# Pooling branch of a two-layer mixer: its group map and scale folded into the branch weights on chip

## What was changed

The pool product and its scaled copy leave the attention stage. VectorE writes the means straight into `brBC`. At the end of the attention steps VectorE multiplies the pool weights, kept in float32 and now transposed by the host, by the pool scale into the block-diagonal `wpool_bf`. For each output chunk c of the gate stage TensorE multiplies them into the pool rows of the branch weights (two 128x128x128 matmuls, `fold_unit`), ScalarE copies the 128x256 result to bf16 in `wfold` (a part of `rx`), and the pool branch product takes its weights from there. The first fold stands ahead of the first gate product, each other one a tile and a half ahead of its use. The projections `p2` rotate over three banks in place of two. The counter `turn` moves with the folds and with the rotation over three.

```diff
-        items.append(("pool", s // 4, s % 4))
     return items
 
 
-COST = {"v": 4, "k": 8, "q": 8, "p2": 8, "cum": 1, "pool": 1}
+COST = {"v": 4, "k": 8, "q": 8, "p2": 8, "cum": 1}
 
 
 def fill_plan():
...
+        wpool_f = sb("wpool_f", [128, 4, 64], F32)
         wpool_bf = sb("wpool_bf", [128, 4, 128], BF16)
         eps_t = sb("eps_t", [128, 1], F32)
         cT_sb = sb("cT_sb", [128, KD], F32)
...
         xr = sb("xr", [128, 2, TT], F32)
         ry = sb("ry", [128, 2, TT], F32)
         rx = sb("rx", [128, 2, TT], F32)
+        wfold = rx[:, 1, 0:256].bitcast(BF16).rearrange("p (c i n) -> p c i n", c=2, i=2)
         sqy = sb("sqy", [128, 3, TT], BF16)
         sqx = sb("sqx", [128, KD, TT], BF16)
         ps = [st.enter_context(nc.psum_tensor("ps%d" % i, [128, TT], F32)) for i in range(8)]
...
-            def pool_unit(l, c, t):
-                out, full = open_bank(("pool", l, c, t), 7)
-                if (l, c, t) == (0, 0, 0):
-                    for i in range(8):
-                        e.wait_ge(wpool_in[i].sem, wpool_in[i][0])
-                e.wait_ge(mean_ready.sem, mean_ready[l, c, t])
-                e.matmul(out[:], lhsT=wpool_bf[:, l * 2 + c, :], rhs=pbf[t % 2], start=True, stop=True).then_inc(full, 1)
-                yield
+            def fold_unit(l, c):
+                s = ring_slot(("p4", l, c))
+                out, full = next_bank(("fold", l, c), 8)
+                e.wait_ge(wpool_ready.sem, wpool_ready[l])
+                for i in range(2):
+                    mm = e.matmul(out[:, i * 128:(i + 1) * 128], lhsT=wpool_bf[:, l * 2 + i, :],
+                                  rhs=k8(s)[:, 4 + i, 384:512], start=True, stop=True)
+                mm.then_inc(full, 1)
 
             def filling(l):
 
                 def pick3(key):
                     turn[0] = (turn[0] + 1) % 3
-                    return open_bank(key, 5 + turn[0])
-                def pick2(key):
-                    turn[0] = 1 - turn[0] % 2
                     return open_bank(key, 5 + turn[0])
 
                 for part in range(3):
...
                         elif what in ("k", "q"):
                             yield from qk_unit(l, what, t, item[2], pick3)
                         elif what == "p2":
-                            yield from p2_unit(l, t, item[2], item[3], pick2)
-                        elif what == "pool":
-                            yield from pool_unit(l, t, item[2])
+                            yield from p2_unit(l, t, item[2], item[3], pick3)
 
             def logits(l, n):
                 g, h, j = STEPS[n]
...
                     else:
                         e.wait_ge(*banks.released(("o", l, t, 7)))
                 if c == 0 and b == 1:
-                    e.wait_ge(*banks.released(("pool", l, 1, t)))
+                    e.wait_ge(mean_ready.sem, mean_ready[l, 1, t])
                     e.wait_ge(*banks.released(("p2", l, 1, t, 3)))
+                if b == 1 and t == 0:
+                    e.wait_ge(*banks.released(("fold", l, c)))
                 k0, k1 = BR_RANGE[b]
                 for k in range(k0, k1):
                     src = qT[:, t, k, :] if k < 4 else brBC[:, t, k - 4, :]
-                    mm = e.matmul(out[:], lhsT=k8(s)[:, k, 384:512], rhs=src, start=k == k0, stop=k == k1 - 1)
+                    w = wfold[:, c % 2, k - 4, :] if b == 1 else k8(s)[:, k, 384:512]
+                    mm = e.matmul(out[:], lhsT=w, rhs=src, start=k == k0, stop=k == k1 - 1)
                 mm.then_inc(full, 1)
 
             def gates(l):
+                fold_unit(l, 0)
                 for c in range(KD):
                     for t in range(NT if c < KD - 1 else 2):
                         for b in range(3):
                             gate(l, c, t, b, 8)
+                        if t == 2:
+                            fold_unit(l, c + 1)
 
             def out_unit(l, t, c):
                 s = ring_slot(("p5", l, c // 4))
...
                         e.wait_ge(xr_ready.sem, xr_ready[nl, "p1", t + 2, KD - 1])
+                        if t == 1:
+                            e.wait_ge(*banks.filled(("b", nl, KD - 1, NT - 1, 1)))
                     elif nl > 0:
                         e.wait_ge(xr_ready.sem, xr_ready[nl - 1, "f1", t + 2, KD - 1])
                 if (nl, what, t) == (0, "p1", 0):
...
-            def pooled(l, c, t):
-                key = ("pool", l, c, t)
+            def folded(l, c):
+                key = ("fold", l, c)
+                if c == 0:
+                    e.wait_ge(att_ready.sem, att_ready[l, 1, 3])
                 e.wait_ge(*banks.filled(key))
-                e.activation(out=brBC[:, t, c, :], in_=ps[banks.at(key)][:], func=AF.Identity,
-                             scale=vec_sb[:, l, V_PSCALE + c:V_PSCALE + c + 1]).then_inc(banks.release(key), 1)
+                e.activation(out=wfold[:, c % 2, :, :].rearrange("p i n -> p (i n)"), in_=ps[banks.at(key)][:, 0:256],
+                             func=AF.Copy).then_inc(banks.release(key), 1)
 
             def attention(l):
                 heads = {n + 2 + LAG: i for i, n in HEAD_END.items()}
...
                             softplus(l, item[1])
                         elif item[0] == "p2":
                             conv_pool(l, *item[1:])
-                        elif item[0] == "pool":
-                            pooled(l, *item[1:])
                     if n in heads and heads[n] < 16:
                         take_sums(l, heads[n] // 8, heads[n] % 8)
 
...
 
             def gates(l):
                 silu_c(l + 1)
+                folded(l, 0)
                 for c in range(KD):
                     for t in range(NT if c < KD - 1 else 2):
                         for b in range(3):
                             gate(l, c, t, b)
+                        if t == 2:
+                            folded(l, c + 1)
 
             def out_unit(l, t, c):
                 if c % 2 == 1:
...
-                pu, pb = pus[:, s % 2, 16:528], pbf[t % 2]
+                pu, pb = pus[:, s % 2, 16:528], brBC[:, t, c, :]
                 invw = cons_sb[:, CON_INVW + c:CON_INVW + c + 1]
                 invc = cons_sb[:, CON_INVC + c * 16:CON_INVC + (c + 1) * 16]
                 lo, hi = slice(0, 64), slice(64, 128)
-                if s >= 2:
-                    p, q = divmod(s - 2, 4)
-                    e.wait_ge(*banks.filled(("pool", l, p, q)))
                 if (l, s) == (0, 0):
                     e.wait_ge(cons_in.sem, cons_in[0])
                 e.wait_ge(win_ready.sem, win_ready[l, c, t])
...
                                         op=ALU.subtract).then_inc(
                             mean_ready.sem, mean_ready.mark((l, c, t)))
 
+            def pool_weights(l):
+                if l == 0:
+                    for i in range(8):
+                        e.wait_ge(wpool_in[i].sem, wpool_in[i][0])
+                e.wait_ge(vec_in[l].sem, vec_in[l][0])
+                e.wait_ge(wzero_ready.sem, wzero_ready[0])
+                for g in range(4):
+                    c, r0 = g // 2, g % 2 * 64
+                    e.tensor_scalar(out=wpool_bf[r0:r0 + 64, l * 2 + c, r0:r0 + 64],
+                                    in0=wpool_f[r0:r0 + 64, l * 2 + c, :],
+                                    scalar1=vec_sb[r0:r0 + 64, l, V_PSCALE + c:V_PSCALE + c + 1], scalar2=None,
+                                    op0=ALU.mult).then_inc(wpool_ready.sem, wpool_ready.mark(l))
             def attention(l):
                 heads = {n + LAG + (3 if i < 16 else 1): i for i, n in HEAD_END.items()}
                 for n in range(len(STEPS) + LAG + 4):
                     if n < KD:
                         multiply(l, "p1", 3, n)
+                    if n == len(STEPS):
+                        pool_weights(l)
                     for item in ENDS[n] if n < len(STEPS) else ():
                         what = item[0]
                         if what == "v":
...
-                    e.dma_start(out=wpool_bf[r0:r0 + 64, l * 2 + g // 2, r0:r0 + 64], in_=w_pool_d[l, g]).then_inc(
+                    e.dma_start(out=wpool_f[r0:r0 + 64, l * 2 + g // 2, :], in_=w_pool_d[l, g]).then_inc(
                         wpool_in[l * 4 + g].sem, wpool_in[l * 4 + g].mark(0, 16))
             for l in range(DEPTH):
                 attention(l)
...
-                e.wait_ge(*banks.filled(("pool", l, 1, 3)))
...
-        "w_pool": np.ascontiguousarray(w_pool, np.float32),
+        "w_pool": np.ascontiguousarray(np.asarray(w_pool, np.float32).transpose(0, 1, 3, 2)),
```

More of the change, by code:

```diff
@@ L342, in build_nc @@
         w2s = view(Y, 8 * K1 + 4112, 2112, F32)
-        pbf0 = view(Y, 8 * K1 + 4112 + 2112, 1024, BF16)
         gsl = view(Y, 0, 8 * K1, F32).rearrange("p (i t) -> p i t", i=4)
@@ L351, in build_nc @@
         w1s = view(X, 4224, 2112, F32)
-        pbf1 = view(X, 6336, 1024, BF16)
-        pbf = (pbf0, pbf1)
         qT = view(M, 0, 16 * K1, BF16).rearrange("p (t c n) -> p t c n", t=NT, c=4)
@@ L472, in build_nc @@
```

(3 more changed lines are left out.)

## The program it belongs to

```python
D_MODEL = 1024; BATCH = 8; SEQ = 2048; DEPTH = 2      # A: 512 channels, B (pool): 256, C (conv): 256

def pool_mixer(u, w_pool, pool_scale):
    b, s, _ = u.shape
    uf = u.astype(jnp.float32)
    cs = jnp.cumsum(uf, axis=1)
    groups = []
    for g, w in enumerate((2, 4, 8, 16)):
        sl = slice(g * 64, (g + 1) * 64)
        cs_g = cs[..., sl]
        lagged = jnp.pad(cs_g, ((0, 0), (w, 0), (0, 0)))[:, :s]
        count = jnp.minimum(jnp.arange(1, s + 1, dtype=jnp.float32), float(w))
        groups.append((cs_g - lagged) / count[None, :, None] - uf[..., sl])
    p = jnp.stack(groups, axis=2).astype(u.dtype)
    y = jnp.einsum('bsgc,gcd->bsgd', p, w_pool).reshape(b, s, 256)
    return y * pool_scale

def hybrid_layer(x, c, ...):
    h = rmsnorm(x, g_mix_pre) * (1.0 + scale_m[:, None]) + shift_m[:, None]
    z = h @ w_in                                    # 5640 columns
    q, k, v, fl, pu, ch, cb, cc, gl = jnp.split(z, cuts, axis=-1)
    br_a = forgetting_attention(q, k, v, fl + b_f)  # 8 heads x 64, causal
    br_b = pool_mixer(pu, w_pool, pool_scale)
    br_c = short_conv(ch, cb, cc, conv_w)
    gates = jax.nn.sigmoid(gl).reshape(b, s, 3, d)
    merged = gates[:, :, 0] * (br_a @ wa) + gates[:, :, 1] * (br_b @ wb) + gates[:, :, 2] * (br_c @ wc)
    x = x + gate_m[:, None] * rmsnorm(merged @ w_out, g_mix_post)
    h2 = rmsnorm(x, g_ff_pre) * (1.0 + scale_f[:, None]) + shift_f[:, None]
    return x + gate_f[:, None] * rmsnorm(jnp.square(jax.nn.relu(h2 @ w_ff1)) @ w_ff2, g_ff_post)
```

## The kernel as it stood

| | |
|---|---|
| Measured time, median of 3 | 2095.9 us |
| Span of the profiled execution, slowest core | 2094.2 us |
| TensorE matmuls busy | 2010.2 us (96%) |
| VectorE busy | 1158.8 us (55%) |
| ScalarE busy | 1045.8 us (50%) |
| GpSimd busy | 248.0 us (12%) |
| Chain that ended last | TensorE 86%, VectorE 4%, ScalarE 3% |
| Attention, 200 to 250 us, busy of 50 us | TensorE 49.69, ScalarE 48.05, VectorE 40.14, GpSimd 14.11 |
| Pool products (L658) in the trace | 16, each 128x512 |
| One scaled copy of a pool product on ScalarE (L1078) | 0.69 us |

### Its profile

The page is one execution under the profiler, slowest core; times in us unless marked ns, Lnnn a source line. Parts: engine busy times, 40 slices in busy tenths (PEclk is TensorE's granted clock), DMA queues, the critical chain, the costliest instruction groups (busy, mean ns, idle before and its releaser), DMA issues.

```text
span 2094.2 us, 31663 instructions; the slowest of 8 cores (2091.6 to 2094.2 us)
## 1 busy us (share of the span) xinstructions
PE 2010.2 (96%) x9765; PEld 958.1 (46%) x9954; DVE 1158.8 (55%) x1737; ACT 1045.8 (50%) x1807; POOL 248.0 (12%) x470
## 2 busy tenths in 40 slices
PE   2999999999999999999999999999999999999997
PEld 1554444444444444444454544444444444444445
DVE  1577766787578400751057786666657761145215
ACT  2789994222586411552138999722237752133212
POOL 5032231000000000000022223300000000000000
PEclk9999999999999999999999999999999999999999
DMA  9403105555355444484431201344543554459443
GB/s 177 131 10 53 20 2 91 101 101 101 101 141 146 77 81 81 105 197 81 74 89 41 48 15 21 64 69 74 94 115 99 123 118 72 73 101 220 74 71 98
DMA packets 28463, 185.84 MB, mean 89 GB/s; under 512 B 3728, under 2 KB 5904, under 8 KB 9744
## 3 DMA queue, kind: packets, MB, share of 16 engines
q0 software_dynamic: 18928, 130.13, 35.8%
q1 hardware_dynamic: 9376, 53.69, 7.4%
HBM read 282.47 MB, written 25.17 MB: 147 GB/s over the span
## 4 chain that ended last, share of the span: by engine, by line
PE 86%; DVE 4%; issue 3%; ACT 3%; DMA 2%; POOL 1%; DVEq 0%; ACTq 0%; POOLq 0%
PE ps L777 21%; PE ps L788 20%; PE ps L736 15%; PE ps L697 5%; PE ps L751 5%; PE ps L712 5%; PE ps L646 5%; PE ps L766 4%; PE ps L636 3%; DMA ring<-w_v 2%; PE ps L614 2%; PE ps L562 1%; DVE Y L1313 1%; PE ps L596 1%; ACT sqx L888 0%
## 5 line engine op out<-in xcount | busy, mean ns | idle before, releaser
L777 PE MATMUL ps<-H,ring 128*128 128x512 bf16 x2006 | 444.1, 379 | 2.1
L788 PE MATMUL ps<-M,ring 128*128 128x512 bf16 x1913 | 420.6, 379 | 1.9
L1027 ACT ACTIVATE X<-ps,bias_sb 128x512 bf16<-128x512 f32 (+3 forms) x640 | 361.1, 631 | 24.1 <-PE ps L697 19.2
L736 PE MATMUL ps<-H,ring 128*128 128x512 bf16 x1506 | 359.6, 379 | 3.8 <-DVE M L1426 2.1
L777 PEld LDWEIGHTS ps<-H,ring 128*128 128x128 bf16 x2048 | 200.4, 98 | 241.6
L788 PEld LDWEIGHTS ps<-M,ring 128*128 128x128 bf16 x1952 | 191.0, 98 | 230.3
L1114 ACT ACTIVATE Y<-ps 128x512 f32<-128x512 f32 x192 | 114.1, 597 | 298.7 <-PE ps L736 298.6
L736 PEld LDWEIGHTS ps<-H,ring 128*128 128x128 bf16 x1536 | 150.0, 98 | 183.1 <-issue 2.6
L982 ACT ACTIVATE Y<-ps 128x512 f32<-128x512 f32 x97 | 57.7, 595 | 345.0 <-PE ps L788 333.4
L712 PE MATMUL ps<-X,M 128*128 128x512 bf16 (+3 forms) x632 | 218.0, 347 | 5.4 <-POOL X L1783 4.3
L1531 DVE TENSOR_TENSOR Y<-ps,Y 128x512 f32<-128x512 f32 x192 | 131.9, 690 | 97.5 <-ACT Y L1114 95.6
(11 more groups left out here) (164 smaller groups left out, 2204.2 us busy)
## 6 DMA issues: line engine op xcount, KB each, us to landing
ring<-w_tiles POOLq DMA_DIRECT2D x92, 1024.0 KB, 9.8
X<-w_ada POOLq DMA_DIRECT2D x20, 1024.0 KB, 9.8
xmix<-M SPq DMA_DIRECT2D x4, 2048.0 KB, 10.4
xff<-X SPq DMA_DIRECT2D x4, 2048.0 KB, 6.6
X<-xmix SPq DMA_DIRECT2D x4, 2048.0 KB, 15.1
Y<-xT POOLq DMA_DIRECT2D x4, 1024.0 KB, 31.0
X<-xT SPq DMA_DIRECT2D x2, 2048.0 KB, 12.5
M<-xT SPq DMA_DIRECT2D x2, 2048.0 KB, 10.2
```

The costliest lines, as they stand in the source:

```text
L736: mm = e.matmul(out[:], lhsT=k8(s)[:, k, b * 128:(b + 1) * 128], rhs=H[:, t, k, :], start=k == 0, stop=k == KD - 1)
L777: mm = e.matmul(out[:], lhsT=k8(s)[:, k, cc * 128:(cc + 1) * 128], rhs=H[:, hf * 2 + tl, k, :], start=k == 0, stop=k == KD - 1)
L788: mm = e.matmul(out[:], lhsT=k32(s)[:, kc, :], rhs=aT(kc, tl), start=kc == 0, stop=kc == 31)
L1027: e.activation(out=PT[:, n % 8, off:TT], in_=ps[n % 3][:, off:TT], func=AF.Exp, bias=bias_sb[:, g, h, j:j + 1], scale=0.125).then_inc(bank ...
```

## On the chip

New time over old: 1.0043, so close to no change.

The changed kernel takes 2104.67 us (median of 5 runs) where the kernel before takes 2095.9 us: a ratio of 1.0043, 95% interval 1.0031 to 1.0054, some 9 us more. The forecast was 2096.5 us, with 2100.5 us as its upper end.

What follows compares the result with a forecast made beforehand. TensorE was taken to bound the kernel nearly everywhere. The terms -3.5 - 2.7 + 2.6 + 4.5 summed to +0.9 us, or 2096.8 us; the forecast was 2096.5 us, range 2091.5 to 2100.5 us.

Steps and rivals of the forecast that it cites:

- the step on layer 0: Layer 0, seam: bank 4 falls to the first branch product, with 4 + 8 branch matmuls behind its release, 2.6 us.
- 4.5 us on the two seams: Seams between attention and gates: 0.9 us in layer 1, 2.6 in layer 0, 1.0 for weight multiplies, added 4.5 us.
- the rotation would hand bank 4: Both seams: bank 4 goes to the first branch product; matmuls behind its release cost 0.9 us (layer 1), 2.6 (layer 0).
- My sum: Whole kernel: -3.5 - 2.7 + 2.6 + 4.5 = +0.9 us, or 2096.8 us.
- 0.5 us per layer: End of attention: VectorE's four small weight multiplies ahead of the last division add 0.5 us in each layer.
- my 2.6: Folds: 32 added matmuls of 128 columns at 0.08 us each with the weight loads, added 2.6 us.
- The pool products: Attention stage: sixteen 128x512 products removed from TensorE at 0.216 us each, 3.5 us less.
- 2.7 us for ScalarE's relief: Attention: without sixteen scaled copies, about half of TensorE's 5.4 us of waits for exponentials goes, 2.7 us less.
- The third bank: Projections: a third bank gives nothing, since they show no wait for a bank.

Runs made afterwards that it cites:

- both edits: Changed kernel with the bank counter set to 7 at the seam and the pool weights multiplied at step 250; ratio 0.9979 to the kernel before.

## Review

### Why the prediction was wrong

- **The main cause.** The kernel became slower because TensorE stands idle at the end of each attention stage and then runs at half clock. From the last value product to the second gate product of tile 1 it took 18.18 us in place of 10.15 in layer 0, and 15.47 in place of 12.02 in layer 1 (core 7): 11.5 us in sum, where the whole kernel lost about 9. With spare matmuls in the idle time, which kept the clock at full, the two took 15.53 and 13.79 us: so about 7.1 us is work that now stands behind the division of the last attention head, which itself ends later, and 4.3 us is slow matmuls. With the bank rotation reset and the pool weights multiplied earlier, and every fold and the third bank kept, the ratio to the kernel before was 0.9979 in place of 1.0043, and the two seams 10.46 and 10.31 us.
- **The place was right, the step on layer 0 was wrong.** I put 4.5 us on the two seams between attention and gates, which lost 11.5. I said that the rotation would hand bank 4, which the last attention head holds until its division, to the first branch product in both layers. In layer 1 it did (a wait of 2.27 us there). In layer 0 it went to the first gate product, so eight more matmuls (1.7 us) stood behind the release than I counted, and the wait for the bank was 3.81 us. The slip was in the counter's value at the end of the attention stage: in the kernel before, the rotation over two banks ends at the same value for two different values ahead of it, and I took the wrong one. With the projections back in two banks, the waits and slow matmuls of layer 0's seam shrank by 5.0 us.
- **What was missing: the clock.** My sum priced every matmul behind the waits at 0.216 us, and no term stood for the slow clock. After waits of 1.26, 1.64 and 3.81 us in layer 0 the granted clock was 0.50 (1.2 GHz) and eight matmuls took 3.57 us in place of 1.89. In all this made the matmuls of core 7 2.7 us longer in layer 0 and 1.7 us in layer 1. With the idle time filled by 24 and 17 spare matmuls the first gate product of layer 0 began as long after the last value product as in the changed kernel (6.0 us) and ran at full clock, and the ratio fell from 1.0043 to 1.0020. That is the largest missing term, 4.4 of some 7 us by which the seams exceeded my 4.5; the eight matmuls (1.7) and the longer multiplies (1.2) are the rest, within 0.3 us. A hint of it stood in the kernel before, on cores that I had not looked at: on three of the eight, slow matmuls followed the wait of 2.14 us in layer 1.
- **A term that was too small.** I took 0.5 us per layer for VectorE's four weight multiplies ahead of the last division; they took 1.10 us. The Trainium skill, page "VectorE: DVE Perf Modes", section "The TRN2 errata", says that an operation on SBUF data pays a fixed extra latency per instruction, so that small ones are dear. The trace agrees: the same operation (a tensor_scalar, float32 in) took 0.25 us for 64 elements per partition and 0.49 us for 512.
- **Roughly right.** A pair of folds took 0.11 us in the gate stage, start to next start, so the 32 cost 1.8 us and not my 2.6. The pool products were worth what I said: the attention stage of layer 0 shrank by 1.83 us, eight times 0.216 and 0.1 more.
- **Too hopeful.** I counted 2.7 us for ScalarE's relief from sixteen scaled copies. On the same core (core 7) TensorE's waits for the exponentials were 4.9 us before and 4.0 in the changed kernel, but the wait for GpSimd's last mask grew from 1.05 to 1.27 us in each layer, and one for a copy by VectorE in layer 1 from 1.2 to 1.9 us. With the projections back in two banks, and the scaled copies still gone, the waits for the exponentials were 1.8 us and 2.9 to 3.3 us on the eight cores, where the kernel before has 1.8 to 2.0 and 3.1 to 3.4. So the relief itself was worth next to nothing.
- **The third bank** helps nothing, as I said: 225.61 us for the attention stage of layer 0 with two banks, 225.63 with three. What it did was to move the rotation, and with it bank 4.

Left open is why, with both edits, the kernel is 4.4 us faster than before, while the traces give about 3 us (1.6 from the stages and 1.4 from the seams); the interval of 0.9967 to 0.9992 holds both. Open is also what decides whether the clock falls behind two short waits: the cores differ in it within one execution.

### What to carry to other kernels

When a change adds or drops an allocation in a rotation of PSUM banks, print which product gets which bank at every change of stage, and check it against the bank that comes free last; put that one to the product that can wait longest. Keep small preparations off the queue of the engine whose last instruction frees that bank. A wait of TensorE is priced with the slow matmuls behind it: look at the granted clock in the stretch after it.

### What the runs showed of the hardware

- Two short waits can be enough to bring the clock down, and need not be. With bank 4 given to a later product, the waits of layer 0 were 1.26 and 1.63 us with one short value product between them; the eight matmuls behind them took 3.13 to 3.50 us on five cores and 1.89 on the other three. In layer 1 of the changed kernel, waits of 1.27 and 1.52 us were followed by eight matmuls in 2.87 to 3.06 us on three cores and in 1.89 on five.
- Matmuls between the waits don't settle it either. Waits of 1.26 and 2.53 us with a fold and eight full matmuls between them left the clock at full on all eight cores. In the kernel before, waits of 1.05 and 2.14 us with twelve matmuls between them were followed by slow ones on three of eight.
- The clock comes back by itself: 0.50, then 0.82, then 1.00 in successive stretches of 5 us. Measured against the seams with filled waits, the slow matmuls cost 1.3 to 2.9 us per core in layer 0 of the changed kernel and 0 to 1.7 us in layer 1.
- Spare matmuls during a wait cost nothing that could be measured and kept the clock at full on every core: 41 of them, and the ratio to the kernel before fell by 0.0023, 4.8 us.
